# Last output-projection sums kept in the attention's banks, and three smaller reorderings, in a two-layer hybrid decoder step

**Profiler page.** The page is one execution under the profiler, slowest core; times in us unless marked ns, Lnnn a source line. Parts: engine busy times, 40 slices in busy tenths (PEclk is TensorE's granted clock), DMA queues, the critical chain, the costliest instruction groups (busy, mean ns, idle before and its releaser), DMA issues.

```text
span 2472.5 us, 45123 instructions
## 1 busy us (share of the span) xinstructions
PE 2406.2 (97%) x17595; PEld 2341.8 (95%) x17595; DVE 1622.5 (66%) x2744; ACT 1221.0 (49%) x2472; POOL 623.5 (25%) x576
## 2 busy tenths in 40 slices
PE   8999999999999899999999999999999998999997
PEld 8999999899999899999999999989999998999997
DVE  4877776635344587777677777664453457877775
ACT  5555655334322465655565656553443225655654
POOL 1233334120000223333423333341100002333333
PEclk9999999989999999999999999999999999999999
DMA  6222233221122212222213222333112231232231
GB/s 229 93 95 95 95 103 123 77 75 50 61 85 86 86 65 91 89 99 96 93 60 107 93 103 78 112 105 109 43 57 69 86 103 51 73 105 97 84 106 56
DMA packets 54178, 221.29 MB, mean 89 GB/s; under 512 B 15856, under 2 KB 18800, under 8 KB 40880
## 3 DMA queue, kind: packets, MB, share of 16 engines
q1 hardware_dynamic: 53968, 218.41, 26.0%
HBM read 213.58 MB, written 6.04 MB: 89 GB/s over the span
## 4 chain that ended last, share of the span: by engine, by line
PE 79%; DVE 12%; ACT 5%; DVEq 2%; issue 1%; POOL 1%; DMA 0%; ACTq 0%; SPq 0%; POOLq 0%
PE pair L1943 12%; PE pair L1945 11%; PE pair L1944 11%; PE pair L1786 9%; PE pair L1790 9%; PE pair L1788 9%; PE S L1943 2%; PE S L1945 2%; PE S L1944 2%; DVE htl L1202 2%; DVE TP L1122 1%; PE S L2057 1%; ACT hth L743 1%; PE TP L2117 1%; PE S L1897 1%
## 5 line engine op out<-in xcount | busy, mean ns | idle before, releaser
L1943 PE MATMUL pair<-xth,hiA 128*128 128x288 f32 x1216 | 358.6, 295 | 0.4
L1944 PE MATMUL pair<-xtl,hiA 128*128 128x288 f32 x1216 | 358.8, 295 | 0.0
L1945 PE MATMUL pair<-xth,loA 128*128 128x288 f32 x1216 | 358.4, 295 | 0.0
L695 ACT ACTIVATE hiA<-TP 128x512 fp32r<-128x512 f32 (+1 forms) x372 | 194.0, 555 | 205.0 <-DVE TP L1127 125.0
L1691 POOL TENSOR_TENSOR loB<-rawB,hiB 128x512 fp32r<-128x512 f32 (+1 forms) x128 | 161.1, 1259 | 493.6 <-ACT hiB L695 493.5
L1113 DVE TENSOR_TENSOR loA<-TP,hiA 128x512 fp32r<-128x512 f32 (+1 forms) x372 | 235.7, 634 | 17.0 <-ACT hiA L695 14.2
L1108 DVE TENSOR_TENSOR loA<-rawA,hiA 128x1024 fp32r<-128x1024 f32 x96 | 119.1, 1242 | 181.9 <-ACT hiA L682 181.2
L1943 PEld LDWEIGHTS pair<-xth,hiA 128*128 128x128 f32 x1216 | 228.0, 188 | 1.1 <-DVE loA L1113 1.1
L1691 POOL TENSOR_TENSOR loB<-rawA,hiB 128x512 fp32r<-128x512 f32 (+1 forms) x120 | 143.3, 1194 | 340.1 <-ACT hiB L695 340.1
L1945 PEld LDWEIGHTS pair<-xth,loA 128*128 128x128 f32 x1216 | 228.7, 188 | 0.0
L1944 PEld LDWEIGHTS pair<-xtl,hiA 128*128 128x128 f32 x1216 | 228.3, 188 | 0.0
(11 more groups left out here) (388 smaller groups left out, 7046.5 us busy)
## 6 DMA issues: line engine op xcount, KB each, us to landing
rawA<-in_wblk SPq DMA_DIRECT2D x104, 512.0 KB, 3.5
rawA<-in_wg SPq DMA_DIRECT2D x44, 1024.0 KB, 4.8
rawB<-in_wg SPq DMA_DIRECT2D x44, 1024.0 KB, 4.7
rawB<-in_wd SPq DMA_DIRECT2D x24, 768.0 KB, 4.1
rawA<-in_wd SPq DMA_DIRECT2D x24, 768.0 KB, 4.4
rawA<-in_wt_d SPq DMA_DIRECT2D x4, 1024.0 KB, 4.8
rawB<-in_wt_d SPq DMA_DIRECT2D x4, 1024.0 KB, 4.7
mcs<-in_mks SPq DMA_DIRECT2D x2, 2048.0 KB, 11.9
```

Source lines behind the costliest of these rows:

```text
L695: nc.scalar.activation(slot((hiA, hiB), prod, n), src, ACT.Copy).then_inc(f_hi, 1)
L1943: nc.tensor.matmul(bank, wt_hi, xt[0], start=start, stop=False, skip_group_check=True)
L1944: nc.tensor.matmul(bank, wt_hi, xt[1], start=False, stop=False, skip_group_check=True)
L1945: last = nc.tensor.matmul(bank, wt_lo, xt[0], start=False, stop=i == n - 1, skip_group_check=True)
```

**Timings so far.**

| | before |
|---|---|
| time, median of 3 | 2475.97 us (2474.82 to 2476.84) |
| the profiled execution's own time | 2475.46 us |
| span of its trace | 2472.5 us |
| TensorE matmul busy | 2406.2 us, 97% |
| VectorE busy | 1622.5 us, 66% |
| ScalarE busy | 1221.0 us, 49% |
| GpSimd busy | 623.5 us, 25% |
| mean granted TensorE clock | 0.988 |

**Reference program.**

```python
# per layer, for a prompt group and a sample group with the same weights (residual x already normalised)
def _swiglu(x, w_gate, w_up, w_down):
    return (jax.nn.silu(x @ w_gate) * (x @ w_up)) @ w_down

x = _layer_norm(ALPHA * x + 0.5 * _swiglu(x, ffn1_w_gate, ffn1_w_up, ffn1_w_down), ln1_g, ln1_b)
h = x @ w_in
xp, q, k, v, xq, gates = jnp.split(h, SPLITS, axis=-1)
...
g = jax.nn.sigmoid(gates.reshape(b, s, N_BRANCH, D_MODEL))
merged = (g[:, :, 0] * (y_pool @ w_br_pool)
          + g[:, :, 1] * (y_swa @ w_br_swa)
          + g[:, :, 2] * (y_x @ w_br_cross))
x = _layer_norm(ALPHA * x + merged @ w_o, ln2_g, ln2_b)
x = _layer_norm(ALPHA * x + 0.5 * _swiglu(x, ffn2_w_gate, ffn2_w_up, ffn2_w_down), ln3_g, ln3_b)
```

**Change tried.**

- The second half's sums of output chunks 6 and 7 go to the second banks of `S` and `TP`, where the first half's were, and no longer to `pair`. TensorE waits there for the first half's sums of the same chunk to be read. The head's unit 0 then waits for nothing of the output projection, and its unit 1 waits for the reading of chunks 4 and 5.
- In the second feed-forward's head the mean of the norm's second half moves from between units 0 and 1 to behind chunk 2 of unit 1's first product, and the variance from behind chunk 5 of that product to behind chunk 5 of the second one. VectorE adds the second half's residuals one place earlier each.
- At the joint of the head and the seven-product units (u == HEADS) ScalarE copies `u3`, and VectorE forms `c22`, ahead of the rounding of hidden sums and not at the start of the next unit.
- At the start, memory tokens come in four pieces of two chunks, not two of four, with the first weights behind the first piece and the second weights behind the last.
- In the attention, the projection of the cross query's first block goes ahead of the transposes of `v`, and the first group's transposes come after chunk 6 of the projection around them, not after chunk 4.

```diff
--- before.py
+++ after.py
@@ -296,7 +296,7 @@
 
             if m < 6:
                 return pair[m % 2][:, h, 0:TH]
-            return pair[m % 2][:, 0, 0:TH] if h else (S, TP)[m % 2][:, 1, 0:TH]
+            return (S, TP)[m % 2][:, 1, 0:TH]
 
         def raw_of(qq):
 
@@ -312,7 +312,7 @@
 
 
         cst_in, x_in, par_in = sem("cst_in"), sem("x_in"), sem("par_in")
-        mem_in = [sem("mem_in0"), sem("mem_in1")]
+        mem_in = [sem(f"mem_in{i}") for i in range(4)]
         raw_in = [sem("raw_in0"), sem("raw_in1")]
         raw_mem_in = [sem("raw_mem_in0"), sem("raw_mem_in1")]
         fraw_in = [sem("fraw_in0"), sem("fraw_in1")]
@@ -580,9 +580,10 @@
                     src, n = wd[(fb * len(PARTS) + SEQ[u][1]) * 4 + SEQ[u][2]], 4 * P * pairs_of(SEQ[u])
                 sp.dma_start(fraw[u % 2][:, 0:n], src).then_inc(fraw_in[u % 2], 16)
 
-            for s in range(2):
-                sp.dma_start(mem[:, 4 * s:4 * s + 4, :], mem0[:, 4 * s:4 * s + 4, :]).then_inc(mem_in[s], 16)
-                sp.dma_start(raw[:, s, :], wblk[s]).then_inc(raw_in[s], 16)
+            for i in range(4):
+                sp.dma_start(mem[:, 2 * i:2 * i + 2, :], mem0[:, 2 * i:2 * i + 2, :]).then_inc(mem_in[i], 16)
+                if i in (0, 3):
+                    sp.dma_start(raw[:, i // 3, :], wblk[i // 3]).then_inc(raw_in[i // 3], 16)
             load_pair(1)
             load_pair(2)
             sp.dma_start(x[:, :, :], x0).then_inc(x_in, 16)
@@ -702,7 +703,7 @@
                     act.wait_ge(f_done, done(fb, "H", 0, q // 2, 1))
                 elif fb == 0:
                     if s == EXTRA:
-                        act.wait_ge(mem_ready, 2)
+                        act.wait_ge(mem_ready, 4)
                     elif s < 4:
                         act.wait_ge(blk_done, 2 * PAIR_MEM)
                 elif f == 1:
@@ -744,11 +745,12 @@
 
             act.wait_ge(small_set, 1)
             nc.scalar.activation(small[:, 60:61], small[:, 61:62], ACT.Copy)
-            for s in range(2):
-                act.wait_ge(mem_in[s], 16)
-                cs = slice(4 * s, 4 * s + 4)
+            for i in range(4):
+                act.wait_ge(mem_in[i], 16)
+                cs = slice(2 * i, 2 * i + 2)
                 nc.scalar.activation(memh[:, cs, :], mem[:, cs, :], ACT.Copy).then_inc(mem_hi, 1)
-                round_w(0, s)
+                if i in (0, 2):
+                    round_w(0, i // 2)
 
             for s in range(2):
                 round_w(1, s)
@@ -838,9 +840,13 @@
                         if u + 1 < FU:
                             fill(fb, u + 1, prod)
 
-                    if old:
-                        act.wait_ge(f_done, done(fb, u - 1, "P7"))
-                        nc.scalar.activation(u3[:, :], al[(u - 1) % 2], ACT.Copy).then_inc(al_act, 1)
+                    def copy_u3(v):
+
+                        act.wait_ge(f_done, done(fb, v, "P7"))
+                        nc.scalar.activation(u3[:, :], al[v % 2], ACT.Copy).then_inc(al_act, 1)
+
+                    if old and u > HEADS + 1:
+                        copy_u3(u - 1)
                     if on and u > HEADS:
                         fill(fb, u, "P6")
                         fill(fb, u, "P7")
@@ -873,6 +879,7 @@
                     if u + 1 < FU:
                         fill_a21(fb, u + 1)
                     if u == HEADS:
+                        copy_u3(u)
                         round_hidden(fb, 1, 0)
                     elif g:
                         copy_u2()
@@ -1157,11 +1164,12 @@
 
             nc.vector.memset(eps[:, :], LN_EPS)
             nc.vector.memset(small[:, 60:62], 1.0).then_inc(small_set, 1)
-            for s in range(2):
-                cs = slice(4 * s, 4 * s + 4)
-                dve.wait_ge(mem_hi, s + 1)
+            for i in range(4):
+                cs = slice(2 * i, 2 * i + 2)
+                dve.wait_ge(mem_hi, i + 1)
                 nc.vector.tensor_tensor(meml[:, cs, :], mem[:, cs, :], memh[:, cs, :].bitcast(F32), ALU.subtract).then_inc(mem_ready, 1)
-                rest_w(0, s)
+                if i in (0, 2):
+                    rest_w(0, i // 2)
             for i in range(1, PAIR_MEM):
                 for s in range(2):
                     rest_w(i, s)
@@ -1268,10 +1276,13 @@
                     groups = H_GROUPS[j_old // 2] if g_old else []
                     r, r_old = u % 2, (u - 1) % 2
 
-                    if g_old:
-                        dve.wait_ge(al_act, 2 * g_count(fb, u - 1))
+                    def sum_c22(v):
+                        dve.wait_ge(al_act, 2 * g_count(fb, v))
                         dve.drain()
-                        nc.vector.tensor_tensor(c22[:, :], u3[:, :], de[r_old], ALU.add).then_inc(de_read, 1)
+                        nc.vector.tensor_tensor(c22[:, :], u3[:, :], de[v % 2], ALU.add).then_inc(de_read, 1)
+
+                    if g_old and u > HEADS + 1:
+                        sum_c22(u - 1)
                     if d_old:
                         dve.wait_ge(f_done, done(fb, u - 1, "P7"))
                         onto_x(u - 1, 1, 1, al[r_old], True).then_inc(al_dve, 1)
@@ -1303,6 +1314,8 @@
                                                        in1=c22[:, :], op0=ALU.mult, op1=ALU.mult)
                     if more:
                         first_sums(fb, u + 1)
+                    if u == HEADS:
+                        sum_c22(u)
                     if d:
                         dve.wait_ge(f_done, done(fb, u, "P6"))
                         onto_x(u, 0, 1, al[r], True).then_inc(al_dve, 1)
@@ -1424,20 +1437,21 @@
                 center(l, n, 0)
                 if n == 2:
                     tail_onto_x(fb - 1, 0, 1)
+                else:
+                    residual(4, 1)
                 reciprocal(l, n, 0)
                 for c in range(KC):
                     scale(n, 0, c)
                     if c > 0:
                         rest_of_x(0, c - 1)
                     if n == 1 and c in (1, 4):
-                        residual(4 + c // 4, 1)
+                        residual(5 + c // 4, 1)
                     if n == 2 and c in (1, 4):
                         tail_onto_x(fb - 1, 1 + c // 4, 1)
                 rest_of_x(0, KC - 1)
                 if n == 2:
                     tail_onto_x(fb - 1, 3, 1)
                 else:
-                    residual(6, 1)
                     residual(7, 1)
                 center(l, n, 1)
                 dve.drain().then_inc(t_free, 1)
@@ -1805,12 +1819,12 @@
                 if u is not None:
                     pe.wait_ge(pair_free[s], u + 1)
 
-            def project(l, qq, s, u, halfway=None):
+            def project(l, qq, s, u, meanwhile=None, after=4):
 
                 begin(qq, s, u)
                 for c in range(KC):
-                    if c == KC // 2 and halfway:
-                        halfway()
+                    if c == after and meanwhile:
+                        meanwhile()
                     last = mm3(lambda h: pair[s][:, h, 0:TH], wt(s, c), (xs(xh, c), xs(xl, c)), c, KC)
                 last.then_inc(blk_done, 1)
 
@@ -1852,7 +1866,7 @@
                 for s in range(2):
                     begin(l * 2, s, l * 2)
                     for c in range(KC):
-                        pe.wait_ge(mem_ready, c // 4 + 1)
+                        pe.wait_ge(mem_ready, c // 2 + 1)
                         last = mm3(lambda h: pair[s][:, 0, 0:N_MEM], wt(s, c, split_of(2 * l)),
                                    (lambda h: memh[:, c, :], lambda h: meml[:, c, :]), c, KC, (0,))
                     last.then_inc(blk_done, 1)
@@ -1954,8 +1968,8 @@
                         pe.wait_ge(head_out if w else head_silu, head_count(fb, h, 1))
                     elif h == 1:
                         pe.wait_ge(head_out if w else head_silu, head_count(fb, g, 0))
-                    elif f == 1 and g == 0:
-                        pe.wait_ge(pair_free[w], n_use(fb // 2, Q_WO + 3) + 2)
+                    elif f == 1 and g == 1:
+                        pe.wait_ge(pair_free[w], n_use(fb // 2, Q_WO + 2) + 2)
                     elif f == 0 and fb > 0:
                         pe.wait_ge(tail_add, tail_count(fb - 1, 2 + w, 1))
 
@@ -1976,7 +1990,9 @@
                     begin_block(g, w, h)
                     for c in range(KC):
                         chunk(g, w, h, c)
-                        if fb and (g, w, h, c) == (1, 0, 0, 5):
+                        if n == 1 and (g, w, h, c) == (1, 0, 0, 2):
+                            mean(l, n, 1)
+                        if fb and (g, w, h, c) == ((1, 1, 0, 5) if n == 1 else (1, 0, 0, 5)):
                             variance(l, n, 1)
 
                 for h in range(2):
@@ -1992,7 +2008,7 @@
                             if c == lag:
                                 begin_block(0, 1, h)
                             chunk(0, 1, h, c - lag)
-                    if fb and h == 0:
+                    if n == 2 and h == 0:
```

(6 more changed lines are left out.)

**Forecast.** TensorE was taken to set the end, so the change is worth the idle time it takes away and does not bring back. Terms +8, -6 and -4 sum to -2, near 2473.5 us; predicted 2473 us, range 2463 to 2481.

**Outcome.** Run time stayed within half a per cent, up by 0.39%.

| | before | with the change |
|---|---|---|
| time, median of 6 | 2475.39 us (2472.92 to 2477.68) | 2484.53 us (2482.80 to 2488.41) |
| ratio to before | | 1.0039 (95% interval 1.0027 to 1.0050) |
| the profiled execution's own time | 2475.46 us | 2488.41 us |
| span of its trace | 2472.5 us | 2486.6 us |
| TensorE matmul busy | 2406.2 us, 97% | 2415.7 us, 97% |

The change makes the kernel 9 us slower. The profiled execution is the slowest of the six, so its trace holds some 4 us that the median does not.

The account below looks back on a forecast made before the run.

Parts of the forecast that it names:

- The step on the second head: Second feed-forward's head, both layers: old wait goes, but second half starts 2.5 to 3 us later; +4 us a layer, +8.
- the clock's fall: Second feed-forward's head: if the granted clock of 0.50 returns behind new idle stretches, each layer loses about 3 us more.
- The step on the joint: Each feed-forward's joint: u3 copied ahead of the rounding, so four idles holding 6.0 us should go; -6 us.
- The smaller waits: Waits in the attention and at the start, put as an estimate at -4 us.
- strongest case for the other side: Clock drops in every new idle and the next products take back the joint's gain; near 2481 us.

**Why the prediction was wrong.**

It put the change at -2 us, near 2473 us (2463 to 2481), most likely within 0.2%; the kernel took 2484.5 us, 0.39% longer.

**The main cause of the loss is the new places of the second half's norm on TensorE, the variance's above all and then the mean's, not the new banks.** With both put back to their old places the changed kernel took 2464.2 us, 10.8 us under before; those two places alone, put into the kernel before, gave 2492.1 us, 17.1 us over. Differences of start times in the traces show how, in the first layer (us):

| | before | whole change | whole change, old places | before, new places | whole change, quarters ahead of squares |
|---|---|---|---|---|---|
| first half's reciprocal to second half's mean | 21.12 | 18.11 | 14.56 | 21.61 | 18.11 |
| mean to the variance's last sums | 5.02 | 12.43 | 6.21 | 12.72 | 6.31 |
| those sums to the second half's first product | 5.52 | 5.50 | 5.51 | 5.52 | 5.51 |
| all three | 31.66 | 36.04 | 26.28 | 39.85 | 29.93 |
| time of the kernel | 2475.4 | 2484.5 | 2464.2 | 2492.1 | 2474.6 |

The variance's place is the second row: 6 us a layer. The variance stands behind six chunks of a product that needs the third and fourth weight quarters, and ScalarE and GpSimd make those behind the squares of the same norm. With the quarters made ahead of the squares this part is gone, and 10 us of the time with it. The mean's place is the first row: 3.5 us a layer against the old places. In the changed kernel's first layer VectorE had the sums that the mean needs ready at 843.3, but the mean stood behind three chunks of unit 1 and their second weight quarter and ran at 848.6; with the quarters made in time the second half still came later by as much (29.93 against 26.28 us). The last stretch (root, reciprocal, scaling and splitting) took 5.5 us wherever the variance stood. No run moved the mean or the variance by itself, and each can depend on the other's place: the shares are read from these traces, only the sum is measured.

**The step on the second head had the mechanism and was too small.** The prediction derived the new stall from the quarters' landing behind the squares: the fourth 7.3 us behind the mean, the variance five chunks (2.0 us) later, the second half 2.5 to 3 us later than before. In the trace the fourth quarter was there 7.6 us behind the mean, and the second half started 2.3 us later, or 4.4 us counted from TensorE's arrival, which was 2.0 us earlier. The five chunks took 3.3 us (3.8 in the second layer) and not 2.0, because the clock was at 0.50. The prediction priced the clock's fall at 3 us a layer but took it for an open question, and put the place at +4 us a layer with less than half of that. The clock did fall, behind the wait for the quarters (0.50 from 856.2 to 858.8 us) and behind the wait for the second half (0.50 from 866.6 to 872.0 us), and the stage up to the first seven-product unit grew by 5.2 us in the first layer and 6.8 us in the second: +12 us where the sum had +8. How much of that the clock alone costs was not separated.

**The step on the joint failed.** The prediction took the four idles of 1.5 us (6.0 us) at the joint of the head and the seven-product units for a gain of the same size. The idles went, but one unit later TensorE waited 0.9 us for the copy of `u3` and 1.0 us for `c22`, where it had waited 0.25 us: the copy stands there behind ScalarE's rounding of the hidden sums, and a TensorE that arrives earlier waits for the same chain. From ScalarE's first copy of P1 to the next, the stretch grew by 0.4 us at each of the four joints, with the whole change and with the move alone (in the whole change +3.13 to +3.51 at the second), and the units behind stay that much later: the traces have a loss of 1.6 us and no gain. The move alone, in the kernel before, took 2475.8 us against 2475.0 us, a difference that the spread of the executions does not resolve. A wait's length is what a step costs only if the next thing that TensorE needs is ready that much sooner as well; the prediction followed the chain no further than the wait itself.

**The smaller waits were an estimate of -4 us that no run shows.** The first matmul's wait went from 9.0 to 8.0 us, but at the end of the first feed-forward the changed kernel was 0.4 us behind the kernel before. The attention's waits on the transposes' inputs (2.3 and 1.5 us) are gone; the first layer's attention and output projection gained 2.4 us, the second's lost 1.2 us in the traced execution, whose granted clock there was lower than that of before (0.66 against 0.83 from 1730 to 1750 us). Of the 14.1 us by which the two traces differ, the heads' 12.0 and the joints' 1.6 leave +0.5 us for all else, where the sum had -4. What these moves are worth in the median stays open.

**The range was too narrow at its upper end.** The prediction's strongest case for the other side had named both the clock's fall in every new idle and the joint's gain taken back, and priced them at 2481 us together. Both happened (the clock fell behind the long new idles, though not behind every short one); so the case that was called the strongest was the actual one, and its price lacked 3.5 us.

**What to carry to other kernels.**

A removed wait is worth only what the next dependence leaves of it. Follow TensorE's program past the wait, place by place, and ask of each operand when it is ready, both for the stage (the weight quarters behind the squares) and for the unit behind it (the copy behind the rounding). Put a norm's reductions where their inputs are ready, the mean first, since the squares and all that other engines do behind them start from it; keep products that need the work of those engines behind the variance, not ahead of it. Then enough matmuls lie behind the variance to cover the serial chain that it starts: with ten chunks behind it the chain left 0.4 us of idle, with two chunks it left 3.6 us.

**What the runs showed of the hardware.**

The granted clock does not answer to the same short gaps in the same way each time. In the first layer of the changed kernel waits of 0.39 and 1.47 us for the first two quarters were followed by a clock of 0.50 from 849.0 to 851.8 us:

```profile
849.00:851.80 2.80, 2.80 (x12) 2.65 (x11) 2.13 (x6) 1.64 (x5) 0.76 (x1) 0.50 0.00 0
```

In the second layer of the same execution the same waits (0.38 and 1.48 us) at the same place were followed by 1.00:

```profile
2069.00:2071.50 2.50, 2.50 (x18) 2.18 (x16) 1.92 (x6) 1.44 (x4) 0.55 (x1) 1.00 0.00 0
```

In the kernel with the quarters made ahead of the squares they (0.38 and 1.47 us) were followed by 1.00 too:

```profile
850.00:855.00 5.00, 5.00 (x37) 4.84 (x37) 3.00 (x8) 2.99 (x8) 3.70 (x5) 1.00 0.52 180
```

The slow stretch cost nothing there: from the mean to the variance the first layer took 10.98 us and the second 11.08 us, since TensorE then waited for the third and fourth quarters in both (2.80 and 3.54 us). The mean granted clock of the six executions of the changed kernel was 0.984 to 0.988. The Trainium skill, "TensorE: Matmul & The Clock Gate", Part 1, says of the slow matmuls at a kernel's start that their number changes from run to run of the same kernel; these traces show the like in the middle of a kernel, so a single trace should not be used to price the clock's share of a change of a few microseconds.
